# Layer 0's experts in the order of their token counts, 144 columns for two and 104 for the rest, with a re-ordered opening

## What was changed

- Layer 0: the experts are ranked by token count, highest first (ties by number). Slot r of the loop is the r-th expert; rows are sorted in that order. A list `order` gives the expert of each slot, and the SP queue reads the weights' index from it. Expert 0 is always first (its key is raised), since its weights are fetched before the list is there; the next slots go by count.
- Slots 0 and 1 are 144 columns wide, the other 14 are 104. Spare passes are 104 wide. The list of spare rows has 4 x 16 places and 9 entries instead of 3 x 16 and 7. In layer 1 the widths stay 64, the order stays by number, but the list has the new size.
- The first slots (2 in layer 0 on TensorE, 2 and 3 on ScalarE and VectorE) are unrolled out of the loops.
- The making of the spare list moves behind the gather, and the copy of the first window waits no longer for the starts.
- Opening: tneg, decay and b3 load after the first modulation unit; the exponentials come after the sines; the splits of the modulation units and of the first projection unit come earlier; the norm's sums go ahead of the filters' sums.
- Both layers: the first four branch products (a, half 0) run earlier, two ahead of the gMLP transposes and two behind them, into banks 6 and 7.

```diff
 CAP = (144, 64)
+NARROW = (104, 64)
+HEAD = 2
-SPARE = 3 * NE
-MORE = 7
+SPARE = 4 * NE
+MORE = 9
...
+        def cap(l, e):
+            return CAP[l] if isinstance(e, int) and e < HEAD else NARROW[l]
...
@@ SP
-    for k, (dst, src) in enumerate(((cT[:], ins["cT"]), (cols[:], ins["cols"]), (zT[0:EMB, :], ins["zT"]), (fw, ins["fw"]),
-                                    (dec, ins["decay"]), (tneg, ins["tneg"]), (b3, ins["b3"]))):
+    for k, (dst, src) in enumerate(((cT[:], ins["cT"]), (zT[0:EMB, :], ins["zT"]), (fw, ins["fw"]), (cols[:], ins["cols"]))):
         sp.dma_start(dst, src).then_inc(*now("start_loaded", k, by=16))
     for p in range(RING):
         mod_load(p)
+        if l == 0 and p == 0:
+            for k, (dst, src) in enumerate(((tneg, ins["tneg"]), (dec, ins["decay"]), (b3, ins["b3"]))):
+                sp.dma_start(dst, src).then_inc(*now("decay_loaded", k, by=16))
...
+    def expert_at(e):
+        if l > 0:
+            return e
+        return sp.value_load(order[0:1, bass.ds(e, 1)], min_val=0, max_val=NE - 1)
...
+    if l == 0:
+        sp.wait_ge(*after("windows_ready", "order"))
+    x = expert_at(1)
+    fetch_expert(1, 0, gate, 8, x)
+    fetch_expert(1, 1, up, 8, x)
     with sp.Fori(2, NE) as e:
-        fetch_expert(e, 0, gate, 8)
-        fetch_expert(e, 1, up, 8)
-        fetch_expert(e - 1, 2, down, 4)
+        x = expert_at(e)
+        fetch_expert(e, 0, gate, 8, x)
+        fetch_expert(e, 1, up, 8, x)
+        fetch_expert(e - 1, 2, down, 4, expert_at(e - 1))
...
@@ TensorE: opening
-        modulate(lf)          # between the filter products of the two layers
+    modulate(0)               # behind both
+    modulate(1)
+    norm_sum(0)               # ahead of the filters' sums of squares; modulate(2) behind those
...
@@ TensorE: mixers
+    def early_branch(j):
+        slot = unit(8)
+        if j < 2:
+            pe.wait_ge(*after("gm_gelu", l, 3))
+            pe.wait_ge(*after("a_done", l, HEADS // 2 - 1, ng - 1))
+        else:
+            pe.wait_ge(*after("merge_evac", l, "early", j - 2))
+        project(ps[6 + j % 2][:, 0:n], slot, 512, j * P, j * P + P, n, nk=4, act=aT).then_inc(*now("branch_mm", l, 0, 0, j))
+
+    early_branch(0)
+    early_branch(1)
...                           # the gMLP transposes
+    early_branch(2)
+    early_branch(3)
...
@@ TensorE, ScalarE, VectorE: expert loop
-    gate_up(0, 0).then_inc(X["gate_mm"], 1)
+    gate_up(0, 0, cap(l, e)).then_inc(X["gate_mm"], 1)
...
-    f(he[:, :, sd, :], sorted_h[:, :, bass.ds(w + SHIFT, C), sd], ACT.Copy)
+    f(he[:, :, sd, 0:m_cols], source[:, :, :, sd], ACT.Copy)
...
-    nc.vector.tensor_copy(by_pairs(sorted_y[:, 4:8, bass.ds(w, C)]), pair_of(6, C)).then_inc(X["result_high_half"], 1)
+    nc.vector.tensor_copy(by_pairs(sorted_y[:, 4:8, bass.ds(w, m_cols)]), pair_of(6, wide_cols, m_cols)
+                          ).then_inc(X["result_high_half"], 1)
...
@@ ScalarE: opening
-    for p in range(3):
-        split_at(l, p)        # behind the exponentials and both sines
+    ...                       # split 0 between the sines, 1 and 2 behind the exponentials
@@ squares(0), layer 0, ahead of the reciprocal root
+    split_at(l, 3)
+    split(l, 0)
+    act.wait_ge(*after("filter_pe", "ssq"))
...
@@ VectorE: routing
-    for step in (1, 2, 4, 8):
-        link(tt(other[:, 8:], cur[:, 8:], cur[:, 8 - step:24 - step], ALU.add))
-        cur, other = other, cur
+    if l == 0:
+        square = rt[:, 0:NE * NE].rearrange("p (e f) -> p e f", e=NE)
+        ends = scanA[:, 8:]
+        link(stt(key, load, float(NE), table("order"), ALU.mult, ALU.add))
+        link(tt(square, along(key), down_rows(key), ALU.is_ge))
+        link(nc.vector.tensor_reduce(rank, square, AX.X, ALU.add))
+        link(tt(square, square, along(load), ALU.mult))
+        link(nc.vector.tensor_reduce(ends, square, AX.X, ALU.add))
+        link(tt(square, along(rank), down_rows(table("iota")[:, 0:NE]), ALU.is_equal))
+        link(tt(square, square, along(table("expert_of")), ALU.mult))
+        link(nc.vector.tensor_reduce(slot_expert, square, AX.X, ALU.add))
+        nc.vector.tensor_copy(order, slot_expert).then_inc(*now("windows_ready", "order"))
+        link(tt(starts, ends, load, ALU.subtract))
...
@@ tables on the host
-    CAP[0] * (r + 1), CAP[1] * (r + 1)
+    np.where(e < HEAD, CAP[0], NARROW[0]) + NARROW[0] * r,
+    np.where(e < HEAD, CAP[1], NARROW[1]) + NARROW[1] * r,
+    np.append(NE * 4096, np.arange(NE - 1, 0, -1))
```

More of the change, by code:

```diff
@@ L50 @@
 for _name, _n in (("groups", 4), ("experts", NE), ("iota", max(P, *CAP)), ("block", 2 * T // P), ("row", SPARE),
-                  ("expert_of", SPARE), ("count", MORE), ("limit0", SPARE), ("limit1", SPARE)):
+                  ("expert_of", NE), ("count", MORE), ("limit0", SPARE), ("limit1", SPARE), ("order", NE)):
     TABLES[_name] = (_at, _at + _n)
@@ L190, in build, with branch_of @@
         ylo4, yhi4 = pair(44, 4), pair(0, 4)
+        br_a = f32v(52, 60, n=4)
+        def branch_of(b, j):
+            return br_a[:, j] if b == 0 else br[:, b, j]
         lgT = kb(44, 46)
@@ L198, in build @@
         spare_scratch = kb(53, 57)
-        flagA, flagB, hits = spare_scratch[:, 0:32 + SPARE], spare_scratch[:, 80:112 + SPARE], spare_scratch[:, 256:256 + MORE * SPARE]
+        flagA, flagB, hits = spare_scratch[:, 0:32 + SPARE], spare_scratch[:, 96:128 + SPARE], spare_scratch[:, 256:256 + MORE * SPARE]
+        spread = spare_scratch[:, 192:192 + SPARE]
+        at_place, at_product = (spare_scratch[:, a:a + NE * NE].rearrange("p (r e) -> p r e", r=NE) for a in (0, 256))
         rt = kb(57, 59)
@@ L212, in build @@
         spare_list = misc[:, 220:220 + 3 * MORE].bitcast(mybir.dt.int32)
-        listed = misc[:, 244:244 + 3 * MORE]
-        over, place = misc[:, 268:268 + SPARE], misc[:, 316:316 + SPARE]
-        posw = misc[:, 364:372].rearrange("p (q t) -> p q t", q=2)
+        listed = misc[:, 248:248 + 3 * MORE]
+        over, place = misc[:, 276:276 + SPARE], misc[:, 340:340 + SPARE]
+        posw = misc[:, 404:412].rearrange("p (q t) -> p q t", q=2)
+        order = misc[:, 412:428].bitcast(mybir.dt.int32)
+        slot_expert, rank, slot_start, slot_total, load, key = (misc[:, a:a + NE] for a in (428, 444, 460, 476, 492, 508))
         def expert_buffers(l):
@@ L568, in _ @@
                                True, True).then_inc(*now("filter_pe", "k", lf, c))
-                        modulate(lf)
+                    modulate(0)
+                    modulate(1)
                     pe.wait_ge(*after("tables_loaded", 2))
[L571 to L578, removed]
                 else:
@@ L593, in _ @@
                 norm_sum(0)
+                if l == 0:
+                    for lf in range(DEPTH):
+                        for c in range(2):
+                            pe.wait_ge(*after("filter_squared", lf, c))
+                            for d in range(2):
+                                last = mm(ps[0][:, lf * HY:lf * HY + HY], ones[:], ksq[:, lf, c, d * HY:d * HY + HY],
+                                          c == 0 and d == 0, c == 1 and d == 1)
+                    last.then_inc(*now("filter_pe", "ssq"))
+                    modulate(2)
                 modulate(3)
@@ L881, in _ @@
                         for j in range(4):
+                            if half == 0 and b == 0:
+                                continue
                             if chunk >= 4:
@@ L983, in _, with gate_up, down_product @@
                             last.then_inc(*now("gathered", l, b, k // 4))
[L985 removed]
+                def gate_up(slot, first, m_cols):
                     for m in range(KF):
[L987 removed]
+                        last = project(ps[first + m // 2][:, (m % 2) * wide_cols:(m % 2) * wide_cols + m_cols], slot, FE, m * P, m * P + P, m_cols, act=he)
                     return last
[L990 removed]
+                def down_product(c, m_cols):
                     for k in range(KF):
[L992 to L993 removed]
+                        last = mm3(ps[4 + c // 2][:, (c % 2) * wide_cols:(c % 2) * wide_cols + m_cols], weights(2, k, D, c * P, c * P + P),
+                                   (hl[:, k, 0, 0:m_cols], hl[:, k, 1, 0:m_cols]), k == 0, k == KF - 1)
                     return last
@@ L1026, in _ @@
                 expert_out(1, -1)
-                with pe.Fori(2, NE) as e:
+                if l == 0:
+                    expert_in(2)
+                    expert_out(2, -1)
+                with pe.Fori(3 if l == 0 else 2, NE) as e:
                     expert_in(e)
@@ L1145, in _ @@
                 if l == 0:
+                    act.wait_ge(*after("filter_dve", "arg", 0))
+                    f(fh[:, 0, :], fr_, ACT.Sin).then_inc(*now("filter_act", "sin", 0))
+                    split_at(l, 0)
+                    act.wait_ge(*after("filter_dve", "arg", 1))
+                    f(fh[:, 1, :], fr_, ACT.Sin).then_inc(*now("filter_act", "sin", 1))
```

(103 more changed lines are left out.)

109 lines of the change are left out of this document (58 added, 51 removed).

## What the kernel has to compute

```python
hc = modulate(xc, norm1_g[l], mod_c[0], mod_c[1])           # context tokens; x alike
y = token_mixer(h, ...)     # w_in -> attention a, Hyena b, gMLP m
                            # (sigmoid(p_gate) * (a@w_pa, b@w_pb, m@w_pc)).sum @ w_out
x = x + mod[2] * y
x = x + mod[5] * moe_ffn(modulate(x, norm2_g[l], mod[3], mod[4]), ...)

def moe_ffn(h, router_w, router_b, w_gate, w_up, w_down):
    aff = sigmoid(h @ router_w); sel = aff + router_b
    # best group by its two highest sel, then top 2 inside it; comb = their aff / sum
    for e in range(16):
        hid = silu(h @ w_gate[e]) * (h @ w_up[e])             # 1024 -> 512
        out = out + comb[..., e:e + 1] * (hid @ w_down[e])    # 512 -> 1024
```

## Where the time went without the edit

| | before |
|---|---|
| median of 3 runs | 1716.46 us (1714.12 to 1717.8) |
| the profiled execution | 1718.41 us, span 1716.3 us |
| busy: PE, DVE, ACT | 1376.8 (80%), 1110.5 (65%), 976.2 us (57%) |
| granted TensorE clock, mean of the span | 0.895 |
| read from HBM | 320.23 MB, 187 GB/s over the span |
| chain that ended last | PE 59%, DVE 16%, ACT 12%, DMA 10%, issue 3% |
| fetches of each expert weight (gate, up, down) | x64 of 1024.0 KB: 2 halves, 16 experts, 2 layers |

### One profiled run, no edit

One profiled execution on the slowest core, in us unless ns is written; L12 is line 12 of the kernel. 1 busy time (PEld: TensorE's weight loads), 2 busy tenths in 40 slices (PEclk: granted clock), 3 DMA queues, 4 the chain that ended last, 5 costly groups with the idle time before them and its releaser, 6 DMA issues.

```text
span 1716.3 us, 36819 instructions
## 1 busy us (share of the span) xinstructions
PE 1376.8 (80%) x15914; PEld 1021.9 (60%) x15950; DVE 1110.5 (65%) x1323; ACT 976.2 (57%) x1059; POOL 39.3 (2%) x31
## 2 busy tenths in 40 slices
PE   3497799799998668999999686669699756766665
PEld 1264444444444268999999553446588636766664
DVE  5544655437465476888888276466557567999993
ACT  4546533353432645788787366655265356888882
POOL 3400000000000000000000000000000000000000
PEclk9798889999998979999999897879899867888887
DMA  8320214025554011999997444025357514999981
GB/s 300 139 75 10 99 49 147 1 99 197 196 196 148 1 50 59 380 346 346 353 347 259 165 142 172 23 87 196 123 197 254 188 46 147 392 395 395 393 341 72
DMA packets 149961, 322.64 MB, mean 188 GB/s; under 512 B 4843, under 2 KB 18476, under 8 KB 149868
## 3 DMA queue, kind: packets, MB, share of 16 engines
q1 hardware_dynamic: 149180, 319.46, 51.8%
q0 software_dynamic: 688, 1.84, 0.3%
HBM read 320.23 MB, written 1.05 MB: 187 GB/s over the span
## 4 chain that ended last, share of the span: by engine, by line
PE 59%; DVE 16%; ACT 12%; DMA 10%; issue 3%; SPq 0%; ACTq 0%; DVEq 0%
PE banks L503 56%; DMA stage<-in_moe_w_up 9%; DVE wlo L1518 9%; ACT whi L1101 5%; ACT arena L1101 5%; DVE arena L1518 3%; PE banks L737 1%; ACT L1101 1%; ACT h L1101 1%; DVE arena L1526 1%; DVE arena L1522 1%; PE banks L1067 1%; DVE arena L1736 1%; DVE xT L1526 0%; DVE arena L1523 0%
## 5 line engine op out<-in xcount | busy, mean ns | idle before, releaser
L1518 DVE TENSOR_TENSOR wlo<-stage,whi 128x2048 bf16<-128x2048 f32 (+3 forms) x264 | 673.0, 2579 | 208.6 <-ACT whi L1101 208.5
L503 PE MATMUL banks<-arena,whi 128*128 128x144 bf16 (+3 forms) x6652 | 594.9, 228 | 126.2 <-DVE wlo L1518 99.6
L1101 ACT ACTIVATE whi<-stage 128x2048 bf16<-128x2048 f32 (+3 forms) x264 | 555.3, 2131 | 37.3 <-DMA stage<-in_moe_w_gate 18.1
L503 PEld LDWEIGHTS banks<-arena,whi 128*128 128x128 bf16 x6656 | 471.6, 104 | 169.0 <-issue 97.7
L503 PE MATMUL banks<-arena,wlo 128*128 128x144 bf16 (+3 forms) x3324 | 551.6, 227 | 1.1 <-issue 1.1
L1101 ACT ACTIVATE arena<-banks 128x512 f32<-128x512 f32 (+6 forms) x351 | 178.1, 533 | 435.3 <-PE banks L503 314.4
L503 PEld LDWEIGHTS banks<-arena,wlo 128*128 128x128 bf16 x3328 | 334.5, 104 | 18.7 <-issue 1.9
L503 PE MATMUL banks<-h,whi 128*128 128x512 bf16 (+1 forms) x1232 | 296.7, 334 | 30.9 <-DVE h L1518 26.6
L503 PE MATMUL banks<-arena 128*128 128x128 bf16 (+8 forms) x1255 | 210.3, 326 | 59.4 <-DVE arena L1518 28.7
L503 PE MATMUL banks<-h,wlo 128*128 128x512 bf16 (+1 forms) x618 | 206.3, 334 | 0.1
L503 PEld LDWEIGHTS banks<-h,whi 128*128 128x128 bf16 x1248 | 121.0, 99 | 117.5 <-issue 20.4
(11 more groups left out here) (142 smaller groups left out, 911.5 us busy)
## 6 DMA issues: line engine op xcount, KB each, us to landing
stage<-in_moe_w_gate SPq DMA_DIRECT2D x64, 1024.0 KB, 10.4
stage<-in_moe_w_up SPq DMA_DIRECT2D x64, 1024.0 KB, 7.7
stage<-in_moe_w_down SPq DMA_DIRECT2D x64, 1024.0 KB, 8.5
stage<-in_w_mod SPq DMA_DIRECT2D x24, 2048.0 KB, 9.2
stage<-in_w_in SPq DMA_DIRECT2D x14, 2048.0 KB, 8.0
stage<-in_w_out SPq DMA_DIRECT2D x4, 2048.0 KB, 8.9
stage<-in_w_in SPq DMA_DIRECT2D x6, 1024.0 KB, 5.3
stage<-in_w_pa SPq DMA_DIRECT2D x4, 1024.0 KB, 5.2
```

The lines of the kernel that those rows point to most:

```text
L503: return nc.tensor.matmul(o, a, b, start=start, stop=stop)
L1101: return nc.scalar.activation(o, i, func, **kw)
L1518: return nc.vector.tensor_tensor(o, a, b, op)
```

## Expected

The largest term was layer 0's expert stage, bound by TensorE, with DMA transfers the next limit. Sum: 1716.5 - 25 (narrow experts) + 1.5 (ordering) - 9 (opening) - 8 (branch products) = 1676 us, range 1658 to 1698.

## On the chip

Faster: a run takes 3.5% less time than it did.

The changed kernel takes 1655.72 us (median of 4, 1650.59 to 1660.97) against 1716.93 us (median of 4): ratio 0.9646, 95% interval 0.9612 to 0.9681, so 61 us or 3.5% faster. The forecast was 1676 us with a range from 1658, so the gain was larger than forecast by half. The profiled execution took 1660.97 us (span 1659.1 us); it is the longest of the four, so its trace holds 57.2 of the 61 us.

A forecast was written before the change was run, and what follows sets the result against it.

The forecast's parts named there:

- TensorE limits layer 0's experts at 144 columns: Layer 0's expert stage: TensorE busy all of 60.00 us, 18.0 us an expert; at 104 columns about 13 us, near the transfers.
- A narrow expert takes 16.2 us: Layer 0's expert stage, 14 places at 104 columns: 16.2 us each instead of 18.0, so 25 us saved.
- Ordering lengthens the chain ahead of the gather: Layer 0, VectorE ahead of the gather: ordering by count adds 1.5 us; the longer spare list falls where VectorE waits anyway.
- The opening is worth 9 us: Kernel's start: b3 loading later (about 3 us) and two splits (4.88, 3.27 us) moved ahead of the chain; 9 us counted.
- The branch products fill 6 us of idle time in layer 0 and 2 in layer 1: Four early branch products fill TensorE's idle time before 335.76 us: 6 us in layer 0; 2 us in layer 1.
- Strongest way to end slower: A third layer 0 expert over 104 tokens forces a serial spare pass, 50 us, about 1726 us; chance under one in ten.
- The 2 us held back on the opening: Kernel's start: some of the opening's gain was expected to come back as transfers or VectorE time, leaving 9 us counted.

## Review

### Why the forecast of the gain was too small

The main cause of the measured 61 us is the width of 14 of layer 0's 16 expert places. With all sixteen at 144 columns and everything else as changed, the kernel takes 1691.9 us instead of 1655.7: 36 us, and in the traces the expert stage takes 306.1 instead of 270.6 us. The rest is the opening (12.8 us in the traces) and the four branch products that run earlier (2.4 us in layer 0, about 7 in layer 1). The forecast was 1676 us, 20.3 us too slow.

- *TensorE limits layer 0's experts at 144 columns, at 18.0 us an expert; the transfers would limit them at 104.* Right. The turn is 15.96 us after the change, with 395 GB/s moved. With 64 columns it stays 15.95 us and the kernel gains 3.5 us, within its spread; with a sixth of the bytes left out it falls to 14.71 us, and then VectorE is busy all the time. For 6.29 MB in 15.96 us, the Trainium skill, DMA: Bandwidth & Descriptors, "Where 436 GB/s comes from", names 435 GB/s as the ceiling of the ports and about 358 GB/s as the memory's side for one core of two. The runs show 394 to 395 GB/s sustained with one core at work, above the second and below the first, so here the measured rate is the limit to reckon with.
- *A narrow expert takes 16.2 us, and 14 x 1.8 = 25 us are saved.* This is the step that failed, in its size: the stage gave 33.1 us, 8 us more than the term, of the 20.3 us that the forecast was short. One part is the price of an expert. Once the loop runs steadily a turn is 18.0 us before and 15.96 us after, 2.04 us less and not 1.8. The turn of layer 1, which stood for the transfers' limit, is 15.96 us by the chain and was read as 15.8 from a count of products in 60 us; 16.2 held a margin above it for a lower granted clock, and the clock stayed at 1.00 with TensorE busy 51.5 of 60 us. That makes 14 x 2.04 = 28.6 us. The other part is that a price for each narrow expert is not the stage. Between the loads of the third and of the sixteenth expert's gate weights 25.2 us went (231.9 to 206.7), with two turns of 14.9 us, shorter than the transfers' pace, right behind the wide places. Behind the sixteenth's load another 9.3 us went (58.0 to 48.7). There the width still counts: that piece takes 58.9 us in the changed kernel with all places at 144 columns, 48.7 with 104 and 44.7 with 64. And 1.4 us came back at the start (13.8 to 15.2). The two wide places don't hide under the transfers altogether: with all sixteen places at 104 columns, by number, the stage takes 267.05 us instead of 270.6.
- *Ordering lengthens the chain ahead of the gather by 1.5 us; the longer spare list costs nothing.* Right: 1.3 us, from 34.5 us between two steps around it to 35.8 us, and VectorE is done with the list 1.6 us before it has a split to do. From the gather to the first expert product 1.7 us come back, 0.8 of them in the gather's own products (22.93 to 22.11 us) and 0.9 in the copy of the first window behind it. Ordering shortens nothing by itself. It is what makes 104 columns possible: with the experts by number, one of them (131 tokens) needs a spare pass, and the kernel takes 1727.4 us, slower than before the change.
- *The opening is worth 9 us: a wait of 3 us for b3 goes, and two splits of 4.88 and 3.27 us move ahead of the chain.* The size was near by luck, the account was wrong. Undoing the opening alone moves the first full projection product from 83.33 back to 95.98 us. But the two splits are on the chain after the change as well, 7.69 us in a row. What the new order does is to let them begin earlier: ScalarE's copy ahead of them starts at 44.99 instead of 60.87 us, since the first matmul starts at 5.13 instead of 9.60 us (4.5 us for the loads, where 3 were forecast) and the work between is re-ordered; 3.1 of these 15.9 us come back behind it. How the 15.9 us divide among the re-orderings no run shows.
- *The branch products fill 6 us of idle time in layer 0 and 2 in layer 1.* The sum was close, 8 against 9.6 us, but that is luck, as the parts were not. Putting them back costs 2.4 us in layer 0 and 7.2 in layer 1. In layer 0 the idle time was filled, but the gMLP product stands behind the early products in TensorE's order, VectorE's last steps for branch m wait for it, and the remaining branch products wait for those. Counted from the last transform, these steps begin 17.4 us later (308.55 to 325.91 us) instead of 9.0 us (321.15 to 330.17 us), and the next branch product 22.7 instead of 14.6 us later. The rest of the merge is 10.5 us shorter, so 8.1 us of 10.5 come back as a wait. In layer 1 the splits had been taken for the limit, and there TensorE's products were on the chain ahead of them.
- *Strongest way to end slower: a third expert over 104 tokens, about 50 us.* It did not happen: no spare pass runs, and by the reference's routing the counts are 131, 102, 96 and less. But the condition was too mild. Expert 0, with 62 tokens, always holds one of the two wide places, so a second expert over 104 tokens would have been enough, and only two tokens lie between the second count and the limit. And the price is higher than forecast: 71.7 us between the kernel in which one pass runs and the changed one.

The range from 1658 us was missed by 2.3 us. Each gain but that of layer 0's branch products was put too low, and the largest carried a margin that no measured row asked for. The 2 us held back on the opening were right in kind, as 3.1 us did come back there.

### What to carry to other kernels

When one stage of a kernel already runs at the next limit, read that stage's turn from the chain and take it as it stands for the stage that is to reach it. Then price the beginning and the end of the stage apart from the turns: here 9.3 of 33.1 us were saved behind the last gate load, where the limit of the turns no longer holds. Products moved into idle time gain only what the queue behind them doesn't lose, so follow each engine's order past the place where they are put. Stop narrowing where the transfers begin: from 104 to 64 columns the turn stays, the end of the stage alone gets 4 us shorter, and VectorE's splits would be the next limit of the turn, 1.25 us away.

### What the runs showed of the hardware

- TensorE kept the full clock in layer 0 with 51.5 of 60 us busy at 104 columns. With 64 columns in the same place it was busy 42.06 us and was granted 0.86.
- The same code ran just behind the opening with 0.66 granted in some executions and 0.83 in others (110 to 120 us). Between two of them the same step came 4.1 us apart (121.83 and 125.89 us), 2.4 us of it since the start of the projection products at 70 us. The changed kernel's times spread by 10 us (1650.59 to 1660.97), those of before by 4.
- A spare pass takes 59.3 us when it runs alone. Behind it, with a list of nine entries of which eight are empty, 16.1 us pass before the next product starts, 1.9 us for each empty entry in VectorE's queue; without a spare pass that gap is 2.8 us.
- With transfers as the limit the loads of 6.29 MB an expert took 15.95 to 15.96 us in layer 0 and in layer 1, at 394 to 395 GB/s; beside the kernels that TensorE limits, the same loads moved 349 to 350 GB/s, though the DMA engines' busy share was 0.98 there too. So that share did not tell which of the two was the limit.
